# Seven block products in place of eight for part of the gate and value weights of the feed-forwards

### What is the reference?

```python
D_MODEL, SEQ, D_FF, DEPTH, FFN_RES = 1024, 512, 2816, 2, 0.5

def swiglu(h, w1, w3, w2):
    return (jax.nn.silu(h @ w1) * (h @ w3)) @ w2

def half_ffn(x, g, w1, w3, w2):          # four of these in the first block
    return x + FFN_RES * swiglu(rmsnorm(x, g), w1, w3, w2)

def swiglu_2(h, w_gate_up, w_down):      # two of these in the second block
    g, u = jnp.split(h @ w_gate_up, 2, axis=-1)
    return (jax.nn.silu(g) * u) @ w_down
```

### What was edited?

In rounds 2 to 6, the gate weights of the last three feed-forwards of the first block, and the gate and the value weights of both feed-forwards of the second block, no longer go through the eight block products. 15 chunks of the first block and 20 of the second are concerned, 35 in all. Each chunk's product (256 outputs, 1024 deep, 512 tokens) is cut in two along each of the three sizes. Seven products of blocks (128 outputs, 512 deep, 256 tokens) are made, each 4 x 3 = 12 matmuls of 256 columns, 84 per chunk. For this

- at the start of each such feed-forward VectorE makes four tiles of sums and differences of `h`, and splits them with ScalarE (`differences`);
- for each chunk VectorE makes four combined weight blocks in place in `raw` (`mixed_weights`), and ScalarE and VectorE split seven blocks of 128 x 512 instead of two tiles of 128 x 1024 (a half `wh`/`wl` buffer for each);
- ScalarE copies three partial results of 256 columns out of PSUM, and TensorE goes on adding into the same bank; VectorE joins the results with one add per output tile (`joined`), ahead of the scaling and the gating;
- products 3 and 2 of a chunk come after products 1, 4, 6, 5 of the next chunk, or after the first tile of the next chunk where that isn't changed.

The main parts of the diff:

```diff
+FFNS = (("ffn", 0, 0), ("ffn", 0, 1), ("ffn", 1, 0), ("ffn", 1, 1), ("ffn2", 0), ("ffn2", 1))
+WOVEN = {s: {(w, j) for j in range(2, 7) for w in ("w1", "w3")} if s[0] == "ffn2" else set() if s == ("ffn", 0, 0) else {("w1", j) for j in range(2, 7)} for s in FFNS}
+PARTS = (1, 4, 6, 5)
+SHARE = {1: (0, 0), 5: (0, 0), 3: (0, 0), 2: (1, 0), 4: (1, 1), 6: (1, 1), 7: (0, 1)}
+MOVING = {5: 0, 6: 1, 7: 2, 4: 3}
 BETWEEN = [("xb", 4), ("xb", 5), ("xb", 6), ("xb", 7), ("z", 2), ("z", 3)]
 TURNED = [(0,), (1,), (2,), (3,), (4, 5), (6, 7), (), ()]
+
+
+def rounds(s):
+
+    left = None
+    for j in range(11):
+        for w in ("w1", "w3"):
+            if (w, j) in WOVEN[s]:
+                for p in PARTS:
+                    yield "part", w, j, p
+            else:
+                yield "run", w, 2 * j, 0
+            if left:
+                yield "part", *left, 3
+                yield "part", *left, 2
+                yield "joined", *left, 0
+                left = None
+            if (w, j) in WOVEN[s]:
+                yield "part", w, j, 7
+                yield "joined", w, j, 1
+                left = w, j
+            else:
+                yield "post", w, 2 * j, 0
+                yield "run", w, 2 * j + 1, 0
...
         def plan_ffn(key, w1, w3, w2, with_ada):
-            for j in range(11):
-                wide(key, ("w1",), w1, j * 256, 256, 2 * j)
-                wide(key, ("w3",), w3, j * 256, 256, 2 * j)
-                if with_ada and j > 6:
-                    plan_ada(1)
+            at = {}
+            for what, w, i, p in rounds(key):
+                j = i if what in ("part", "joined") else i // 2
+                if what in ("part", "run") and (w, j) not in at:
+                    at[w, j] = len(chunks)
+                    chunks.append((8, 256, [(0, (w1 if w == "w1" else w3)[:, 256 * j:256 * j + 256])]))
+                n = at[w, j] if (w, j) in at else None
+                if what == "part":
+                    G_of[(key, w, j, "part", p)] = n_mm[0]
+                    part_of[n_mm[0]] = key, w, j, p
+                    order.append(("mm", n_mm[0], n, p, 0, 0, 0))
+                elif what == "run":
+                    G_of[(key, w, i)] = n_mm[0]
+                    order.append(("mm", n_mm[0], n, 128 * (i % 2), 128, 0, 8))
+                else:
+                    if what == "post" and w == "w3" and i % 2 and with_ada and j > 6:
+                        plan_ada(1)
+                    continue
+                tail[n] = (lo_split, n_mm[0])
+                n_mm[0] += 1
...
+        room, before, halves, filled = {}, {}, [0], {}
+        for o in order:
+            if o[0] != "mm":
+                continue
+            g = o[1]
+            some = 1 if g in part_of else 2
+            halves[0] += halves[0] % 2 if some == 2 else 0
+            at = [(halves[0] + i) % (2 * SUBS) for i in range(some)]
+            before[g] = max(filled.get(i, -1) for i in at)
+            filled.update((i, g) for i in at)
+            room[g] = at[0] // 2, 512 * (at[0] % 2)
+            halves[0] += some
+
+        def quarter_of(n, p):
+            k, f = SHARE[p]
+            return raw_view(n)[:, 4 * k:4 * k + 4, 128 * f:128 * f + 128]
...
+        full = ar[:, 28:36, :]
+        diff = ar[:, 6:14, :].rearrange("p a n -> p (a n)").rearrange(quads, c=4, k=4)
+        diff_h = uh[:, 14:22, :].rearrange("p a n -> p (a n)").rearrange(quads, c=4, k=4)
+        diff_l = ul[:, 14:22, :].rearrange("p a n -> p (a n)").rearrange(quads, c=4, k=4)
...
+            def woven_part(s, w, j, p):
+
+                g = G_of[(s, w, j, "part", p)]
+                step(g)
+                if p == 1:
+                    banks.take((s, "X", w, j), True)
+                elif p == 4:
+                    banks.take((s, "Y", w, j), True)
+                b = ps((s, "X" if p in (1, 6, 7) else "Y", w, j))
+                c = slice(256, S) if p in (3, 5) else slice(0, 256)
+                hi, lo = weights(g)
+                if p == 6:
+                    pe.wait_ge(curved, (s, "p1", w, j))
+                elif p == 7:
+                    pe.wait_ge(curved, (s, "p16", w, j))
+                elif p == 3:
+                    pe.wait_ge(worked, (s, "odd", w, j))
+                for k in range(4):
+                    if p in MOVING:
+                        pe.wait_ge(hi_part, (s, "diff", MOVING[p]))
+                        pe.wait_ge(lo_part, (s, "diff", MOVING[p]))
+                        a_h, a_l = diff_h[:, MOVING[p], k, :], diff_l[:, MOVING[p], k, :]
+                    else:
+                        t, h = {1: (k, 0), 2: (4 + k, 0), 3: (4 + k, 256)}[p]
+                        operand((s, "h"), t)
+                        a_h, a_l = hh[:, t, h:h + 256], hl[:, t, h:h + 256]
+                    done = pe.three(b[:, c], hi[:, k, :], lo[:, k, :], a_h, a_l, k == 0 and p in (1, 4, 2), k == 3)
+                done.then_inc(used, g)
+                pe.advance()
+                if p == 7:
+                    banks.drop((s, "X", w, j))
+                elif p == 2:
+                    banks.drop((s, "Y", w, j))
+
             def ffn(s, nxt):
-                for j in range(11):
-                    for w in ("w1", "w3"):
-                        for a in range(2):
-                            product(s, (w, 2 * j + a), hh, hl, (s, "h"))
+                for what, w, i, p in rounds(s):
+                    if what == "run":
+                        product(s, (w, i), hh, hl, (s, "h"))
+                    elif what == "part":
+                        woven_part(s, w, i, p)
...
-                while at[0] < len(mms) and at[0] <= g + 2:
+                while at[0] < len(mms) and before[at[0]] < g:
                     i = at[0]
                     at[0] += 1
                     hi, _, src = split_views(i)
                     act.wait_ge(raw_in[shape[i][0] % RAW], shape[i][0])
-                    if i >= SUBS:
-                        act.wait_ge(used, i - SUBS)
+                    if i in part_of and part_of[i][3] in (3, 5, 6, 7):
+                        act.wait_ge(worked, (*part_of[i], "weights"))
+                    if before[i] >= 0:
+                        act.wait_ge(used, before[i])
...
+            def differences(s):
+                yield 1
+                yield 1
+                for some in ((0, 2), (1, 3)):
+                    for c in some:
+                        act.wait_ge(worked, (s, "diff", c))
+                        act.f(diff_h[:, c, :, :], diff[:, c, :, :], ACT.Copy).then_inc(hi_part, (s, "diff", c))
+                    yield 1
+
+            def woven_part(s, w, j, p):
+                g = G_of[(s, w, j, "part", p)]
+                step(g)
+                act.advance()
+                pq = sq[woven_at[s, w, j] % 2]
+                b = ps((s, "X", w, j))
+                if p == 1:
+                    act.wait_ge(used, g)
+                    act.f(pq[:, 0:256], b[:, 0:256], ACT.Copy).then_inc(curved, (s, "p1", w, j))
+                elif p == 6:
+                    act.wait_ge(used, g)
+                    act.f(pq[:, 256:S], b[:, 0:256], ACT.Copy).then_inc(curved, (s, "p16", w, j))
+                elif p == 7:
+                    act.wait_ge(used, g)
+                    act.f(acc[:, 0:256], b[:, 0:256], ACT.Copy).then_inc(left((s, "X", w, j)), (s, "X", w, j))
...
+            def mixed_weights(s, w, j, p, n):
+
+                def mix(dst, a, b, op):
+                    dve.tt(quarter_of(n, dst), quarter_of(n, a), quarter_of(n, b), op).then_inc(worked, (s, w, j, dst, "weights"))
+
+                if p == 1:
+                    mix(7, 1, 7, SUB)
+                elif p == 4:
+                    dve.wait_ge(worked, (s, w, j, 7, "weights"))
+                    dve.wait_ge(lo_split, G_of[(s, w, j, "part", 4)])
+                    mix(6, 4, 7, SUB)
+                    dve.own()
+                    mix(5, 6, 1, ADD)
+                elif p == 7:
+                    dve.wait_ge(lo_split, G_of[(s, w, j, "part", 5)])
+                    mix(3, 2, 6, SUB)
...
                     at[0] += 1
                     if o[0] == "mm":
                         hi, lo, src = split_views(o[1])
                         dve.wait_ge(hi_split, o[1])
                         dve.tt(lo, src, hi.bitcast(F32), SUB).then_inc(lo_split, o[1])
+                        if o[1] in part_of:
+                            mixed_weights(*part_of[o[1]], o[2])
...
+            def joined(s, w, j, a):
+
+                t = 2 * j + a
+                to = (T1 if w == "w1" else T3)[a][:, :]
+                y = ps((s, "Y", w, j))
+                dve.wait_ge(*((worked, (s, "gv", t - 2)) if w == "w1" else (lo_part, (s, "u", t - 2))))
+                if a:
+                    v = acc[:, 0:256].unsqueeze(1).to_broadcast([128, 2, 256])
+                    dve.wait_ge(*left_of((s, "X", w, j)))
```

(149 more changed lines are left out.)

### Where does the old version spend its time?

One profiled execution on the slowest core, in us unless ns is written; L12 is line 12 of the kernel. 1 busy time (PEld: TensorE's weight loads), 2 busy tenths in 40 slices (PEclk: granted clock), 3 DMA queues, 4 the chain that ended last, 5 costly groups with the idle time before them and its releaser, 6 DMA issues.

```text
span 3150.9 us, 36008 instructions
## 1 busy us (share of the span) xinstructions
PE 3141.7 (100%) x14688; PEld 2594.4 (82%) x14688; DVE 1871.2 (59%) x2685; ACT 1168.8 (37%) x1644; POOL 157.8 (5%) x170
## 2 busy tenths in 40 slices
PE   9999999999999999999999999999999999999999
PEld 8888878888888888888888888887888888788887
DVE  5567467446855467557644685988533368863332
ACT  5322264322233222264422223665322235742221
POOL 2000000000000000000000000122000002300000
PEclk9999999999999999999999999999999999999999
DMA  5345422334542345432232463221232332022322
GB/s 151 98 130 194 125 84 90 96 103 145 188 131 80 99 131 180 139 94 81 92 96 94 147 200 110 84 68 41 96 102 93 100 89 81 28 94 94 106 87 74
DMA packets 334331, 339.79 MB, mean 108 GB/s; under 512 B 12502, under 2 KB 329208, under 8 KB 334168
## 3 DMA queue, kind: packets, MB, share of 16 engines
q1 hardware_dynamic: 332144, 333.80, 33.1%
q0 software_dynamic: 1792, 3.62, 0.4%
q10 hardware_dynamic: 232, 0.06, 0.0%
HBM read 335.36 MB, written 2.10 MB: 107 GB/s over the span
## 4 chain that ended last, share of the span: by engine, by line
PE 93%; DVE 4%; ACT 3%; issue 0%; POOL 0%; DVEq 0%; POOLq 0%
PE ps L138 91%; PE ps L141 2%; ACT ar L95 1%; DVE ar L108 1%; DVE wl L100 1%; DVE ar L100 1%; ACT wh L95 0%; DVE T L108 0%; DVE hl L108 0%; ACT L95 0%; ACT sp L95 0%; DVE ar L123 0%; DVE ar L111 0%; ACT T L95 0%; DVE ar L105 0%
## 5 line engine op out<-in xcount | busy, mean ns | idle before, releaser
L138 PE MATMUL ps<-hh,wl 128*128 128x512 f32 x2760 | 1081.1, 392 | 0.4 <-DVE wl L100 0.4
L138 PE MATMUL ps<-hh,wh 128*128 128x512 f32 x2760 | 1074.5, 389 | 0.0
L138 PE MATMUL ps<-hl,wh 128*128 128x512 f32 x2760 | 1074.1, 389 | 0.0
L100 DVE TENSOR_TENSOR wl<-raw,wh 128x1024 fp32r<-128x1024 f32 (+3 forms) x549 | 653.9, 1193 | 585.7 <-ACT wh L95 585.1
L95 ACT ACTIVATE wh<-raw 128x1024 fp32r<-128x1024 f32 (+3 forms) x549 | 560.4, 1024 | 452.7 <-PE ps L138 452.1
L138 PEld LDWEIGHTS ps<-hh,wl 128*128 128x128 f32 x2760 | 518.2, 188 | 112.4 <-issue 5.3
L138 PEld LDWEIGHTS ps<-hh,wh 128*128 128x128 f32 x2760 | 518.1, 188 | 108.2
L138 PEld LDWEIGHTS ps<-hl,wh 128*128 128x128 f32 x2760 | 518.4, 188 | 105.5 <-issue 0.2
L138 PE MATMUL ps<-ul,wh 128*128 128x512 f32 x1152 | 440.5, 389 | 0.0
L138 PE MATMUL ps<-uh,wl 128*128 128x512 f32 x1056 | 412.0, 390 | 0.0
L138 PE MATMUL ps<-uh,wh 128*128 128x512 f32 x1056 | 411.0, 389 | 0.0
(11 more groups left out here) (253 smaller groups left out, 2666.1 us busy)
## 6 DMA issues: line engine op xcount, KB each, us to landing
raw<-in_ffn_w SPq DMA_DIRECT2D x119, 1024.0 KB, 5.3
raw<-in_w_ada SPq DMA_DIRECT2D x48, 1024.0 KB, 5.2
raw<-in_w_gate_up SPq DMA_DIRECT2D x44, 1024.0 KB, 5.1
raw<-in_m_w_in SPq DMA_DIRECT2D x26, 1024.0 KB, 5.4
raw<-in_w_down SPq DMA_DIRECT2D x16, 1024.0 KB, 4.9
raw<-in_ffn_w SPq DMA_DIRECT2D x16, 768.0 KB, 4.2
raw<-in_w_in SPq DMA_DIRECT2D x12, 1024.0 KB, 5.4
raw<-in_m_w_out SPq DMA_DIRECT2D x8, 1024.0 KB, 4.9
```

The source lines that it names most:

```text
L100: return self.issue(lambda e: e.tensor_tensor(out, a, b, op))
L138: return self.issue(lambda e: e.matmul(out, l, r, start=start, stop=stop, skip_group_check=True))
```

### How fast was the old version?

| | before |
|---|---|
| median of 3 runs | 3152.54 us (3152.4 to 3154.52) |
| profiled execution, its own time | 3152.74 us |
| its span in the profile | 3150.9 us |
| TensorE busy (matmul) | 3141.7 us, 100% of the span, 14688 matmuls |
| TensorE busy (weight load) | 2594.4 us, 82% |
| VectorE busy | 1871.2 us, 59% |
| ScalarE busy | 1168.8 us, 37% |
| GpSimd busy | 157.8 us, 5% |
| DMA queues q1 | 33.1% of 16 engines |
| granted TensorE clock | 1.00 |
| chain that ended last | TensorE 93%, VectorE 4%, ScalarE 3% |

### Did it help?

Slower: a run takes 1.3% more time than it did.

The changed kernel took 3194.02 us (median of 4 runs, 3192.06 to 3194.94) against 3152.58 us: ratio 1.0129, 95% interval 1.0116 to 1.0142. It is 41.4 us slower; 13 us less had been forecast.

A forecast was written before the change was run, and what follows sets the result against it. TensorE alone was taken to bound the kernel where the change acts. Of a 30 us gain, most of the first block's 13 us and only some 2 us of the second's 17 were to remain: about 13 us less, 3139 us, range 3121 to 3161.

The forecast's parts named there:

- The matmul's price: Changed chunks on TensorE: 119 ns per 256-column matmul, 84 cost 10.0 us, gaining 0.87 us per chunk, 30 us for 35.
- VectorE as the limit of the second block's rounds: Second block: VectorE needs 20.7 us a round against TensorE's 20.0, 21.5 with waits; ten rounds return some 2 of 17 us.
- The start of the feed-forward: Start of each changed feed-forward: the prediction gave no term for VectorE's one-time work on sums and differences of `h`.
- The first block keeps most of its gain: First block: a round asks 17 us of VectorE against 20.9, so most of 13 us comes through.
- The forecast of the other side: Second block: VectorE's joins delay combined weights, ScalarE holds back copies, a round takes 23 us; 3160 us; slower 0.23.

### Why was the prediction wrong?

The forecast was 3139 us, 13 us faster; the kernel became 41.4 us slower, 3194.0 us.

**The main cause.** Forming the sums and differences of `h` adds 14.0 us of VectorE work to the first two rounds of each of five feed-forwards. TensorE waited 8.31 us for it in each of three and 9.5 us in all (the longest 3.1 us) at the other two, and ran at the half clock behind most of these waits: about 49 us in all. With 4.5 us of that work taken away per start the 8.31 us wait fell to 3.90 us and the kernel to 3172.4 us. The second cause is one place in ScalarE's queue: a 0.37 us copy that TensorE needed stood behind a split whose input VectorE made late, 1.3 us of wait and 1.62 us of time in each of twelve rounds. With the copy put first the kernel took 3173.9 us, 20.2 us less. With the copy first and the seven products from round 3 on it took 3144.5 us, faster than the kernel before.

**The matmul's price: right.** The prediction drew a line through 226.4 ns at 512 columns and 172.7 ns at 384 and read 119 ns at 256. The trace has 120 ns. Seven products of half-width matmuls cost 10.08 us in place of 10.87, not seven eighths of it (9.51), as some 14 ns of each start don't shrink with its width (226.4 and 120 ns on one line). The gross gain was 27.7 us; 30 had been said.

**VectorE as the limit of the second block's rounds: wrong.** It was put at 30 operations of 0.69 us, 20.7 us a round, and 21.5 with waits. In 20 us of those rounds TensorE was busy for all 20 us and VectorE for 18.77, so about 19 us of a round of 20.2 us. The term that was mis-sized is the price of one operation: its record is 0.69 us long, but successive ones that don't wait for each other start 0.60 us apart (these three starts are 623.28, 623.88 and, behind a wait, 624.67 us):

```profile
623.28 0.69 DVE L100 TENSOR_TENSOR raw<-raw 128x512 f32<-128x512 f32 x1
623.88 0.69 DVE L100 TENSOR_TENSOR wl<-raw,wh 128x512 fp32r<-128x512 f32 x1
624.67 1.42 DVE L100 TENSOR_TENSOR raw<-raw 128x512 f32<-128x512 f32 x2
```

30 x 0.60 = 18 us fit into 20.2, and so do the 19 us that it really is with the operations that do wait. The margin is about 1.2 us a round, so there was little room for more VectorE work. The Trainium skill, "VectorE: DVE Perf Modes", section "Two Vector instructions with no wait between them", has it that only a held instruction needs the earlier ones to have finished; the overlap of these rows agrees. These rounds do save their 0.79 us a chunk, 15.8 us in all, and not the 2 us forecast.

**The start of the feed-forward: left out.** This is the step that failed. The prediction counted VectorE's work per round in the steady state and gave the one-time work at the start no term. The trace of the kernel before had enough for one. Two adds of 2048 columns (each as much as two of 1024) and eight operations of 1024, at 1.19 us for 1024, are about 14 us. VectorE was busy for 185 of 300 us in the first-block feed-forwards:

```profile
600.00:900.00 300.00, 300.00 (x1327) 248.43 (x1326) 184.91 (x275) 83.72 (x106) 1.52 (x2) 1.00 0.44 141
```

From 572 us, when VectorE takes up the gating of round 0, TensorE has 27 us of work ahead of the first product that needs the result. 27 x 0.62 + 14 = 31 us don't fit, even without a wait of VectorE; it took 36 us, until 607.7 us.

The place in the queue has a part in it as well. The last low part of `h` was made by 556 us, but VectorE's first add stands at 577 us, behind the gating of round 0, and VectorE was idle for 7.14 and 3.65 us in between:

```profile
564.99 0.69 DVE L123 TENSOR_REDUCE small<-ps 128x4 f32<-128x512 f32 x1 [7.14 <-PE ps L141]
571.59 1.89 DVE L100 TENSOR_TENSOR T<-ps,R 128x512 f32<-128x512 f32 x3 [3.65 <-ACT R L95]
```

No run put the adds there, and whether the tiles that they write were free then is not shown.

**The first block keeps most of its gain: wrong.** The argument was an average, 17 us of VectorE in a round of 21. The average was near (15.9 us of 21), and says nothing of order. With the copy moved and nothing else, the same load ran without a wait of TensorE in those rounds. The forecast of the other side did name copies held back in ScalarE's queue, but by late combined weights, in the second block, at 3160 us; here it was the high part of a value tile, in the first block.

**What else the runs say.** With the seven products from round 3 on and the copy first, the start's whole cost was expected to go, and 13 us of it stayed: the sums and differences still stand in front of ordinary splits in VectorE's queue, and TensorE waits up to 1.97 us for those. With the adds left out, and the seven products in rounds 2 to 6, that wait was gone in the second block. Whether the rest would go too, with the sums and differences cut into smaller pieces or placed behind the splits, wasn't tried.

### What carries over to other kernels?

A scheme that saves work on the bounding engine by giving more to the others must be costed at its start as well as in its steady state: add up the one-time work and set it against the time the idle engines have before the first result is needed. Where engines run queues in order, look for each short operation that the bounding engine waits for, and at what stands in front of it; here a 0.37 us copy cost 20 us in all. Halved matmuls aren't half the price: read the distance between starts at two widths and draw the line before counting the gain.

### What did the runs show of the hardware?

- fp32r matmuls with a weight load each start 226.4, 172.7 and 120 ns apart at 512, 384 and 256 columns. The weight loads' records (188 to 192 ns) are longer than 120 ns; the distance at 256 columns still lay on the line through the two wider ones (119 ns), so no floor showed there.
- After 8.31 us of idle time TensorE's granted clock was 0.50 in the next 4 us. After a wait of 1.99 us too, 512-column matmuls started 0.43 us apart from the third on, instead of 0.23. After the waits of 1.34 us it stayed 1.00. A short wait of TensorE can thus cost more than its length.
- Successive 512-column VectorE operations without a wait between them started 0.60 us apart, against records of 0.69 us.
